# Moving the weight staging buffers to the front of on-chip memory in a one-core decoder block

## The chip, the core and the metric

The kernel runs on one core of a Trainium2 chip. A core has five engines that run side by side and wait for each other through semaphores: TensorE (PE in the profile, with its weight loads shown apart as PEld), VectorE (DVE), ScalarE (ACT), GpSimd (POOL) and SyncE (SP), which here issues nearly all DMA transfers. They share an on-chip memory, SBUF, of 128 partitions, and TensorE writes its sums to PSUM. The metric is the device time of one launch in microseconds (us), less is better. Three runs of the kernel before took 1003.03, 1003.63 and 1000.1 us, with a median of 1003.03 us.

## The reference

One decoder layer over 1024 tokens of width 1024, all in float32: a mixer (one projection to 1792 columns, split between a pooling group, a gated short convolution and sliding-window attention, then an output projection) and a gated MLP of inner width 2816 with a causal convolution of three taps, each between two RMSNorms. Cut to what matters for the time:

```python
h = rms_norm(x, norm_mix_pre[l])
proj = jnp.einsum('bsd,de->bse', h, w_in[l])                 # 1024 x 1792
u_pool, g_b, g_c, u_conv, q, k, v = jnp.split(proj, offsets, axis=-1)
y_pool = pool_mixer(u_pool, pool_w[l], pool_scale[l])
y_conv = g_b * causal_dwconv(g_c * u_conv, conv_w[l])
y_attn = swa_sink_attention(q, k, v, attn_sinks[l])
mix = jnp.einsum('bse,ed->bsd', jnp.concatenate([y_pool, y_conv, y_attn], axis=-1), w_o[l])
x = x + rms_norm(mix, norm_mix_post[l])
h = rms_norm(x, norm_ffn_pre[l])
up = causal_dwconv(jnp.einsum('bsd,df->bsf', h, ffn_w_up[l]), ffn_conv_w[l]) + ffn_conv_b[l]
gate, val = jnp.split(up, 2, axis=-1)
ff = jnp.einsum('bsf,fd->bsd', jax.nn.silu(gate) * val, ffn_w_down[l])
x = x + rms_norm(ff, norm_ffn_post[l])
```

## The kernel before

Every large product keeps float32's precision with TensorE's shorter float32r type: each operand is split into a rounded high part and a low part (what the rounding left), and `product` (L1438 to L1443) issues three matmuls for each block of 128 rows: high by high (L1441), and the two crossed ones (L1442, L1443). A full matmul has a stationary operand of 128x128 and a moving one of 128x512.

Weights go through one pipeline for the whole kernel. SyncE loads a block of 512 KB (128 partitions x 1024 floats) into one of the four slots of `wraw` (`load_in`, `load_wo`, `load_up`, `load_pair`, `load_down`, L388 to L426). ScalarE rounds it into one of two slots of `whi` (`round_weight`, L633), VectorE subtracts to make `wlo` (`low_weight`, L992), and TensorE multiplies from `whi` and `wlo`. The blocks of `w_in` and `ffn_w_up` arrive as 128-column pieces, so that one row of a transfer is 512 bytes; those of `w_o` and `ffn_w_down` arrive as whole rows of 4096 bytes. The order of everything is written out by hand, each engine with its own list and waits on semaphores.

The stages, by the time in the trace:

- 0 to 57 us: tokens are normed and transposed into `hhi` and `hlo`, with the first two blocks of the projection beside it, in matmuls of 256 columns.
- 57 to 221 us: the rest of the projection, interleaved with attention, pooling and convolution. The weight block (`whi`, `wlo`) is the stationary operand, `hhi` and `hlo` are the moving one.
- 221 to 327 us: the output projection. Its eight weight blocks come through `wraw` too, but are rounded into the place of `hhi` and `hlo` (called `wo_hi`, `wo_lo`); `mhi` and `mlo` hold the mixer's output.
- 327 to 751 us: the MLP's first product, three of the 22 channel pairs plainly, then 19 by a scheme of seven block products in place of eight (`seventh`), whose weight entries go round a ring of six slots, of which two are `whi` and `wlo`, and the others `w2hi`, `w2lo` and parts of `h2hi`, `h2lo`.
- 766 to 995 us: the MLP's last product in two passes of 512 tokens. Here the activations (`ahi`, `alo`) are stationary, and `whi` and `wlo` are the moving operand, 512 columns in a row; the last four blocks of the second pass sit in `w_tail_hi` and `w_tail_lo`.

SBUF tensors are given their addresses in the order in which `build` allocates them, each rounded up to a multiple of 32 bytes per partition. `alloc` (L85) makes one; the lines touched by the change are the list that follows it, L92 to L107. After this list every larger tensor of the kernel is laid out by stages that overlap in place (`h1`, `h2`, `h3`, `x1`, `x2_`, `x3_`). By the program's allocation table, the list begins at byte 16512 of each partition, which is 258 x 64. The small tensors from `cst` to `small` take 3744 bytes with their rounding, so `wraw` begins at 20256, `whi` at 36640, `wlo` at 44832, and `gain_a` at 53024. All four are 32 bytes past a multiple of 64. So are all large tensors behind them, since their sizes are multiples of 64.

Of the kernel before, what the change touches and what calls it, by code (L numbers as in the profile page):

```python
# [18 lines left out]
F32R = mybir.dt.float32r  # L19
# [5 lines left out]
P = 128  # L25
SEQ = 1024
DM = 1024
# [17 lines left out]
RAW = 4  # L45
SPLIT = 2
# [26 lines left out]
def build(nc, consts, x, norm_mix_pre, w_in, pool_w, pool_scale, conv_w, attn_sinks, w_o,  # L73
# [9 lines left out]
    ctx = ExitStack()  # L83
    with ctx:
        def alloc(stack, name, shape, dt=F32):  # L85
            return stack.enter_context(nc.sbuf_tensor(name, shape, dt))
# [2 lines left out]
            return ctx.enter_context(nc.semaphore(name))  # L89


        cst = alloc(ctx, "cst", [P, NC])  # L92
        par_a = alloc(ctx, "par_a", [P, 4 * NF + 8])
        par_b = alloc(ctx, "par_b", [P, 4 * NF])
# [6 lines left out]
        power = alloc(ctx, "power", [P, 1])  # L101
        neg_bias = alloc(ctx, "neg_bias", [P, NF])
        small = alloc(ctx, "small", [P, 2, 6, 4])
        wraw = alloc(ctx, "wraw", [P, RAW, DM])
        whi = alloc(ctx, "whi", [P, SPLIT, DM], F32R)
        wlo = alloc(ctx, "wlo", [P, SPLIT, DM], F32R)
        gain_a = alloc(ctx, "gain_a", [P, DM])  # L107


# [1680 lines left out]
```

How the kernel before makes its waits and increments, by code:

```python
            def buffer_free(n):  # L380
                if not isinstance(n, int) or n >= RAW:
                    sp.wait_ge(w_split, n - RAW + 1)
# [19 lines left out]
            def load_down(n, slot, k):  # L403
                if not isinstance(n, int) or n >= DOWN0 + RAW:
                    sp.wait_ge(w_split, W_SPLIT_DOWN + n - DOWN0 - RAW + 1)
                else:
                    sp.wait_ge(u_split, 4 * (SEVEN - 2 + (n - DOWN0) // 2) + 4)
                sp.dma_start(wraw[:, slot, :], ffn_w_down[0, bass.ds(k * P, P), :])\
                  .then_inc(landed[slot], 16)
# [1 line left out]
            def load_act(m, slot, k, half):  # L411
                if not isinstance(m, int) or m >= RAW:
                    sp.wait_ge(a_split, m - 1)
                sp.dma_start(act_in[:, slot, :],
                             act_dram[bass.ds(k * P, P), half * HALF:(half + 1) * HALF])\
                  .then_inc(act_landed[slot], 16)
# [1 line left out]
            def load_pair(p):  # L419
                for val in range(2):
                    n = UP0 + 2 * p + val
                    if p - 2 < PLAIN:
                        sp.wait_ge(w_split, n - RAW + 1)
                    else:
                        sp.wait_ge(u_split, 4 * (p - 2 - PLAIN) + 4)
                    sp.dma_start(wraw[:, n % RAW, :].rearrange("p (k c) -> p k c", k=KD),
                                 w_up_v[:, :, p * P + val * DFF:(p + 1) * P + val * DFF])\
                      .then_inc(landed[n % RAW], 16)
# [1079 lines left out]
            def set_free(m):  # L1508
                pe.wait_ge(*taken[m - 2])
```

## Time and profile before

| | |
|---|---|
| median of three runs | 1003.03 us |
| the profiled execution's own time | 1003.03 us |
| its span in the trace | 1001.2 us |
| TensorE busy | 983.2 us, 98% of the span |
| VectorE busy | 613.3 us, 61% |
| ScalarE busy | 407.8 us, 41% |
| GpSimd busy | 158.2 us, 16% |
| moved by DMA | 104.90 MB, 105 GB/s on average |

The profile is of one execution. What lies around its span is 1003.03 - 1001.2 = 1.8 us. "Busy" for TensorE counts time in which at least one matmul was in flight. One full matmul is shown as 389 ns long, but the next begins 227 ns after it, so the rate is read from the starts, not from the lengths. The line of 40 digits shows how busy a unit was in each fortieth of the span (9 is 90% or more); the granted TensorE clock is in tenths of full speed. The chain of waits follows the work that ended last back to the start: what stands in it is what the time is made of, and an engine that idles beside it costs nothing.

### The profile page before, as it was taken

To read this page: it belongs to the slowest core of one execution; us is meant where nothing else is said; L and a number is where in the kernel's file an instruction comes from. 1 tells how busy PE (TensorE), PEld (TensorE's weight loads), DVE (VectorE), ACT (ScalarE), POOL (GpSimd) and SP (SyncE) were. 2 spreads that over 40 slices of the span, in tenths; PEclk is the share of its full clock that TensorE was granted. 3 is DMA by queue.
4 is the path that set the end of the run, shared out by engine and by line. 5 is a ranking of instruction groups with operands and counts; after the bars stand their busy time and mean duration, and the time that the engine had idled before them with its cause. 6 is when DMAs were issued, how large, how long until landed. Compare 5 with 4: busy or idle time off the path is not lost.

```text
span 1001.2 us, 11938 instructions
## 1 busy us (share of the span) xinstructions
PE 983.2 (98%) x4580; PEld 810.0 (81%) x4580; DVE 613.3 (61%) x641; ACT 407.8 (41%) x624; POOL 158.2 (16%) x143
## 2 busy tenths in 40 slices
PE   8999999999999998999999999999999999999997
PEld 7988777777888887888888888888887888888886
DVE  4646786664555579777677677677665333344454
ACT  5525444443343335444445445445433323333342
POOL 2200000000111832332242232232200000000001
PEclk9999999999999999999999999999999999999999
DMA  6511110016223321232223223223315444455553
GB/s 221 154 49 37 43 43 22 25 61 209 85 85 104 86 84 47 80 93 86 75 79 90 84 66 102 85 64 105 105 64 191 155 139 144 157 191 197 182 175 126
DMA packets 84911, 104.90 MB, mean 105 GB/s; under 512 B 3849, under 2 KB 63489, under 8 KB 84865
## 3 DMA queue, kind: packets, MB, share of 16 engines
q1 hardware_dynamic: 84737, 104.20, 31.9%
q8 instruction: 31, 0.51, 0.2%
q14 instruction: 15, 0.12, 0.0%
q0 software_dynamic: 128, 0.07, 0.0%
HBM read 84.33 MB, written 19.92 MB: 104 GB/s over the span
## 4 chain that ended last, share of the span: by engine, by line
PE 91%; DVE 3%; DMA 2%; ACT 1%; POOL 1%; issue 1%; SPq 0%; DVEq 0%; POOLq 0%; ACTq 0%
PE ps L1441 29%; PE ps L1442 29%; PE ps L1443 29%; PE ps L1451 1%; PE ps L1549 1%; PE ps L1572 1%; DMA wraw<-in_w_in 1%; PE ps L1550 1%; PE ps L1558 1%; PE ps L1576 1%; DMA wraw<-in_w_o 1%; DMA act_in<-act_dram 0%; DVE hlo L992 0%; PE ps L1587 0%; DVE w2lo L1316 0%
## 5 line engine op out<-in xcount | busy, mean ns | idle before, releaser
L992 DVE TENSOR_TENSOR wlo<-wraw,whi 128x1024 fp32r<-128x1024 f32 x60 | 75.8, 1265 | 138.1 <-ACT whi L633 137.8
L633 ACT ACTIVATE whi<-wraw 128x1024 fp32r<-128x1024 f32 x60 | 63.4, 1058 | 173.4 <-PE ps L1443 169.3
L1441 PE MATMUL ps<-whi,ahi 128*128 128x512 f32 x320 | 124.6, 389 | 1.6 <-DVE alo L1269 1.6
L1443 PE MATMUL ps<-whi,alo 128*128 128x512 f32 x320 | 124.5, 389 | 0.0
L1442 PE MATMUL ps<-wlo,ahi 128*128 128x512 f32 x320 | 124.5, 389 | 0.0
L1441 PE MATMUL ps<-hhi,whi 128*128 128x512 f32 (+1 forms) x256 | 96.4, 376 | 2.3 <-DVE hlo L1010 2.3
L1442 PE MATMUL ps<-hlo,whi 128*128 128x512 f32 (+1 forms) x256 | 93.7, 366 | 0.0
L1443 PE MATMUL ps<-hhi,wlo 128*128 128x512 f32 (+1 forms) x256 | 93.7, 366 | 0.0
L563 POOL TENSOR_SCALAR meansq<-sumsq 128x1 f32<-128x1 f32 x28 | 7.6, 272 | 526.7 <-ACT x2b L804 241.7
L595 POOL TENSOR_TENSOR w_sums<-wraw 128x1024 f32<-128x1024 f32 x19 | 46.7, 2459 | 255.2 <-DVE h2lo L1316 103.4
L1441 PEld LDWEIGHTS ps<-whi,ahi 128*128 128x128 f32 x320 | 60.1, 188 | 14.4 <-DVE alo L1269 2.0
L1443 PEld LDWEIGHTS ps<-whi,alo 128*128 128x128 f32 x320 | 60.1, 188 | 12.6
L1442 PEld LDWEIGHTS ps<-wlo,ahi 128*128 128x128 f32 x320 | 60.1, 188 | 12.4
L1441 PE MATMUL ps<-h2hi,whi 128*128 128x512 f32 x168 | 65.5, 390 | 0.0
L1442 PE MATMUL ps<-h2lo,whi 128*128 128x512 f32 x168 | 65.4, 389 | 0.0
L1443 PE MATMUL ps<-h2hi,wlo 128*128 128x512 f32 x168 | 65.4, 389 | 0.0
L1441 PEld LDWEIGHTS ps<-hhi,whi 128*128 128x128 f32 x256 | 49.1, 192 | 10.0 <-DVE hlo L1010 2.7
L1443 PEld LDWEIGHTS ps<-hhi,wlo 128*128 128x128 f32 x256 | 49.1, 192 | 7.6
L1442 PEld LDWEIGHTS ps<-hlo,whi 128*128 128x128 f32 x256 | 49.1, 192 | 7.4 <-issue 0.5
L1441 PE MATMUL ps<-hhi,mhi 128*128 128x512 f32 x128 | 51.3, 401 | 2.2 <-DVE hlo L992 2.2
L1442 PE MATMUL ps<-hlo,mhi 128*128 128x512 f32 x128 | 50.6, 395 | 0.0
L1443 PE MATMUL ps<-hhi,mlo 128*128 128x512 f32 x128 | 50.5, 394 | 0.0
(196 smaller groups left out, 2215.8 us busy)
## 6 DMA issues: line engine op xcount, KB each, us to landing
wraw<-in_ffn_w_up SPq DMA_DIRECT2D x44, 512.0 KB, 5.1
wraw<-in_ffn_w_down SPq DMA_DIRECT2D x44, 512.0 KB, 3.4
act_dram<-yv SPq DMA_DIRECT2D x22, 512.0 KB, 2.6
act_in<-act_dram SPq DMA_DIRECT2D x42, 256.0 KB, 3.5
wraw<-in_w_in SPq DMA_DIRECT2D x14, 512.0 KB, 4.0
xin<-in_x SPq DMA_DIRECT2D x8, 512.0 KB, 4.3
wraw<-in_w_o SPq DMA_DIRECT2D x8, 512.0 KB, 3.3
xres<-in_x SPq DMA_DIRECT2D x8, 512.0 KB, 4.2
```

The costliest lines, as they stand in the source:

```text
L595: pool.tensor_tensor(w_sums[:, 0:2, :], raw[:, 0:4:3, :], raw[:, 2:3, :].broadcast_to([P, 2, HALF]), ALU.add)\
L633: act.activation(hi[:, slot, :], wraw[:, base % RAW, :], ACT.Copy)\
L992: dve.tensor_tensor(lo[:, slot, :], wraw[:, base % RAW, :], hi[:, slot, :], ALU.subtract).then_inc(w_split, 1)
L1441: pe.matmul(acc, w_hi, x_hi, start=first, stop=False, skip_group_check=looped)
L1442: pe.matmul(acc, w_hi, x_lo, start=False, stop=False, skip_group_check=looped)
L1443: return pe.matmul(acc, w_lo, x_hi, start=False, stop=last, skip_group_check=looped)
L1451: last = pe.transpose(ps[:, b + k // 4, (k % 4) * P:(k % 4 + 1) * P], rows[:, k * P:(k + 1) * P], ident)
L1549: pe.matmul(acc, q, k_hi[:, kv, keys], start=True, stop=False)
L1550: last = pe.matmul(acc, q, k_lo[:, kv, keys], start=False, stop=True)
L1558: last = pe.transpose(ps[:, 6, i * P:(i + 1) * P], prob[:, u % 2, i, :], ident)
L1572: last = pe.matmul(acc, v_tok[:, b, cols], pt_cur[:, heads, :].rearrange("p h q -> p (h q)"), start=True, stop=b == 0)
L1576: last = pe.matmul(acc, v_tok[:, b - 1, cols], pt_prev[:, heads, :].rearrange("p h q -> p (h q)"), start=False, stop=True)
```

## The change

Three allocations move from behind the small tensors to before them. Nothing else is edited: the instructions of every engine, their order and their waits are the same (PE 3665 rows, DVE 576, ACT 392, POOL 141, SP 155, with no row that differs). What differs is the byte addresses that they carry.

```diff
@@ -89,6 +89,9 @@
             return ctx.enter_context(nc.semaphore(name))
 
 
+        wraw = alloc(ctx, "wraw", [P, RAW, DM])
+        whi = alloc(ctx, "whi", [P, SPLIT, DM], F32R)
+        wlo = alloc(ctx, "wlo", [P, SPLIT, DM], F32R)
         cst = alloc(ctx, "cst", [P, NC])
         par_a = alloc(ctx, "par_a", [P, 4 * NF + 8])
         par_b = alloc(ctx, "par_b", [P, 4 * NF])
@@ -101,9 +104,6 @@
         power = alloc(ctx, "power", [P, 1])
         neg_bias = alloc(ctx, "neg_bias", [P, NF])
         small = alloc(ctx, "small", [P, 2, 6, 4])
-        wraw = alloc(ctx, "wraw", [P, RAW, DM])
-        whi = alloc(ctx, "whi", [P, SPLIT, DM], F32R)
-        wlo = alloc(ctx, "wlo", [P, SPLIT, DM], F32R)
         gain_a = alloc(ctx, "gain_a", [P, DM])
```

By the two allocation tables:

| tensor | byte before | byte after | moved by | before, past a multiple of 64 / 256 | after |
|---|---|---|---|---|---|
| `wraw` | 20256 | 16512 | -3744 | 32 / 32 | 0 / 128 |
| `whi` | 36640 | 32896 | -3744 | 32 / 32 | 0 / 128 |
| `wlo` | 44832 | 41088 | -3744 | 32 / 32 | 0 / 128 |
| `cst` | 16512 | 49280 | +32768 | 0 / 128 | 0 / 128 |
| `par_a` to `small` | 18720 to 20064 | 51488 to 52832 | +32768 | as before | as before |
| `gain_a` and all behind it | 53024 on | 53024 on | 0 | 32 / 32 | 32 / 32 |

## Rows read from the trace of the kernel before

**Rows 1.** The page's head, and the busy times of the engines

```profile
span 1001.2 us, 11938 instructions
PE 983.2 (98%) x4580; PEld 810.0 (81%) x4580; DVE 613.3 (61%) x641; ACT 407.8 (41%) x624; POOL 158.2 (16%) x143
```

**Rows 2.** The page's chain of waits, by engine

```profile
PE 91%; DVE 3%; DMA 2%; ACT 1%; POOL 1%; issue 1%; SPq 0%; DVEq 0%; POOLq 0%; ACTq 0%
```

**Rows 3.** Groups of instructions by shape: high-by-high matmuls that read whi

```profile
L1441 PE MATMUL ps<-whi,ahi 128*128 128x512 f32 x320 | 124.6, 389 | 1.6 <-DVE alo L1269 1.6
L1441 PE MATMUL ps<-hhi,whi 128*128 128x512 f32 x192 | 77.2, 402 | 0.0
...
L1441 PE MATMUL ps<-h2hi,whi 128*128 128x512 f32 x168 | 65.5, 390 | 0.0
...
L1441 PE MATMUL ps<-r_hi,whi 128*128 128x512 f32 x96 | 37.3, 389 | 0.0
...
L1441 PE MATMUL ps<-hhi,whi 128*128 128x256 f32 x64 | 19.1, 299 | 2.3 <-DVE hlo L1010 2.3
```

**Rows 4.** Timeline of PE, last product: start us, us, engine, line, operation

```profile
800.18 0.39 PE L1442 MATMUL ps<-wlo,ahi 128*128 128x512 f32 x1
...
802.90 0.39 PE L1442 MATMUL ps<-wlo,ahi 128*128 128x512 f32 x1
```

**Rows 5.** Timeline of PE, projection in a quiet stretch

```profile
59.90 0.39 PE L1441 MATMUL ps<-hhi,whi 128*128 128x512 f32 x1
...
65.79 0.39 PE L1443 MATMUL ps<-hhi,wlo 128*128 128x512 f32 x1
```

**Rows 6.** Timeline of PE, the matmuls of 256 columns

```profile
24.69 0.28 PE L1441 MATMUL ps<-hhi,whi 128*128 128x256 f32 x1
...
27.09 0.28 PE L1443 MATMUL ps<-hhi,wlo 128*128 128x256 f32 x1
```

**Rows 7.** Timeline of PE, projection behind an attention step

```profile
209.71 0.40 PE L1442 MATMUL ps<-hlo,whi 128*128 128x512 f32 x1
...
212.25 0.39 PE L1441 MATMUL ps<-hhi,whi 128*128 128x512 f32 x1
```

**Rows 8.** Chain of waits in order of time, start of the kernel

```profile
2.59 7.97 DMA wraw<-in_w_in
10.58 1.07 ACT whi L633
...
12.89 2.27 DVE hlo L1010 x2
```

**Rows 9.** Chain of waits in order of time, start of the output projection

```profile
225.40 5.89 DMA wraw<-in_w_o
...
235.83 0.43 PE ps L1441
```

**Rows 10.** DMA throughput in 40 slices, 0 to 20 us

```profile
GB/s 0 0 0 147 238 385 418 344 393 361 279 229 213 253 353 324 342 344 303 293 289 309 346 400 426 410 410 393 418 279 49 0 0 0 0 49 164 344 393 98
```

**Rows 11.** DMA throughput in 40 slices, 216 to 236 us

```profile
GB/s 0 0 0 0 0 0 0 0 0 156 344 393 238 221 254 320 164 8 123 262 393 279 107 41 262 393 393 401 279 270 388 402 354 331 341 314 292 279 279 283
```

**Rows 12.** Tile wraw: time from issue to landing of its transfers, us

```profile
DMA to landing us min/median/max: 3.1/4.0/9.8
```

**Rows 13.** Groups by shape, VectorE on operands at either address

```profile
L1114 DVE TENSOR_TENSOR pt_cur<-ps,cst 128x512 f32<-128x512 f32 x16 | 11.0, 690 | 0.9 <-PE ps L1558 0.8
...
L1424 DVE TENSOR_TENSOR ob<-ps,gain_a 128x512 f32<-128x512 f32 x8 | 5.5, 692 | 12.8 <-ACT yg L972 12.6
```

**Rows 14.** Who waited for whom on the weight pipeline, us in total, times, longest

```profile
ACT whi L633 <- PE ps L1443: 169.3, 42, 8.7
...
ACT whi L633 <- DMA wraw<-in_w_in: 4.1, 1, 4.1
```

**Rows 15.** Windows of the output projection's start: us, busy, then clock, DMA share, GB/s

```profile
234.70:238.00 3.30, 3.30 (x9) 2.55 (x8) 0.13 (x1) 2.13 (x4) 0.75 (x2) 0.50 1.11 282
239.00:242.00 3.00, 3.00 (x14) 2.45 (x14) 2.73 (x4) 1.15 (x2) 0.17 (x1) 1.00 0.34 117
```

## The prediction, made before the changed kernel ran

> **What bounds the kernel now.** I read the head of the page first: TensorE is busy for 983.2 of 1001.2 us [rows 1], and 91% of the chain of waits is its own work [rows 2]. So the time is the number of matmuls times the distance between two starts, plus a few places where something else is late. The distance comes from the timeline. In the last product twelve steps take 802.90 - 800.18 = 2.72 us, 226.7 ns each [rows 4]; in the projection 26 steps take 65.79 - 59.90 = 5.89 us, 226.5 ns each [rows 5]. Matmuls of 256 columns follow each other in (27.09 - 24.69) / 20 = 120.0 ns [rows 6]. The difference, 106.7 ns for 256 columns, is one column per cycle at 2.4 GHz, and 512 columns are 213.3 ns; so every matmul of either width pays 13.3 ns beside its columns. By the code there are 3900 full matmuls of this kind, 3900 x 226.7 = 884 us.
>
> The places where another thing ends the wait: the start, where the first weight block lands 7.97 us after its issue and the work behind it reaches TensorE at 15.2 us [rows 8], and the start of the output projection, where a block of `w_o` takes 5.89 us [rows 9]; TensorE idles there and comes back with a granted clock of 0.50 (1.2 GHz), at which it runs for about 3.3 us [rows 15]. Both transfers write `wraw`, which the change moves. Elsewhere the pipeline waits for TensorE: ScalarE's rounding sat idle 169.3 us for slots to come free, and 4.1 us, once, for a transfer [rows 14].
>
> **The change, part by part.** No instruction, order, wait or size changes. What is new is one property of three tensors: they start at a multiple of 64 bytes instead of 32 past one, and lie 3744 bytes lower relative to everything from `gain_a` on. The three keep their distances to each other, and the small tensors keep their place within a line of 256 bytes. The cost is whatever each reader and writer makes of that.
>
> *TensorE reads.* Instructions that read `whi` or `wlo` as either operand: three per row of the groups, 3 x (320 + 192 + 168 + 96 + 64) = 2520 [rows 3]. In 960 of them, those of the last product, they are the moving operand. The trace has no full matmul with an aligned operand, so I bound it from both sides. The most that can go is the whole 13.3 ns: in the 960, 12.8 us; or, if it hangs on the stationary operand, in the other 1560, 20.8 us. I take nothing, for this reason: a contiguous run of 2048 bytes that begins at 32 past a multiple of 64 touches one line of 64 bytes more than it must, while `hhi` is read as four runs of 512 bytes with the same offset, four lines more, and the 256-column form as two runs. If the excess lines cost anything, these would differ; they cost 226.7, 226.5 and (beside the columns) the same 13.3 ns [rows 4 to 6]. On the other side stands the slowest stretch with the clock at full: behind an attention step eleven starts take 212.25 - 209.71 = 2.54 us, 230.9 ns each [rows 7], 4.2 ns more. If the new addresses did that to all 2520, it would cost 10.6 us. I take nothing here either, since 0 is what both quiet rows show at their different addresses.
>
> *DMA writes into `wraw`.* Already now, transfers to tensors at 32 past a multiple of 64 run at up to 426 GB/s between 0 and 20 us [rows 10], and the 512-byte rows of `ffn_w_up` between 228 and 233 us at up to 402 GB/s [rows 11], beside transfers of whole rows. A write path that suffered from the half-line start would not come this near in both. Value: 0. Bounds by the landing times of this tile, 3.1 to 9.8 us [rows 12]: the two transfers on the chain could give back 7.97 - 3.1 + 5.89 - 3.1 = 7.7 us, and with the shorter idle time the half clock's 3.3 / 2 = 1.6 us [rows 15], together 9.3; or they could lose 9.8 - 7.97 + 9.8 - 5.89 = 5.7 us. All other transfers are covered by the idle time of ScalarE in front of its rounding [rows 14]; if that cover were gone, a late block would stand in the chain as here.
> The Trainium skill (DMA: Bandwidth & Descriptors, "How a descriptor splits into AXI transactions") counts beats of 32 bytes from the 256-byte boundary below a start, for reads; `wraw` is only written by DMA. If it held for writes it would speak against this change: a 512-byte row from 32 past a boundary is 17 beats and from 128 past it 20, a 4096-byte row 129 and 132. My estimate from that is 7.97 x 3/17 + 5.89 x 3/129 = 1.5 us more, 1004.5 us, which is inside the forecast's own range. No row here has a destination 128 past a boundary with enough traffic to test it.
>
> *VectorE, ScalarE and GpSimd on the three tensors.* The nearest pair of rows: VectorE multiplying PSUM by `cst`, which starts at a multiple of 64, took 690 ns for 128x512, and by `gain_a`, which starts 32 past one, 692 ns [rows 13]. So 2 ns of 690, 0.3%. The start has one rounding and one subtraction on the chain, together 12.89 - 10.58 = 2.3 us [rows 8]: under 0.01 us. Everything else of this kind lies in idle time.
>
> *Sum.* The profiled execution took 1003.03 us, which is also the median: 1003.03 + 0 + 0 + 0 = **1003.0 us**. The three runs before lie between 1000.1 and 1003.63 us, so about 0.5%, 5 us, is what a measurement of this kernel can tell from no change. Own range of this case: 999 to 1006 us.
>
> **The rivals.**
>
> *Faster: the constant 13.3 ns is the price of the offset.* If any half-line start costs once for each moving operand, however many runs it has, the 960 matmuls of the last product lose it, 12.8 us: 990.2 us. For it: the constant is real, it appears in every matmul whose operands are all offset, and no full matmul in the trace has aligned ones. Against it: a cost of misalignment should grow with the runs, and doesn't. Were it the stationary operand's, it would be the 1560 and 982.2 us, against which stands that the loads are the same 128 columns in all rows and run beside the matmuls; I give that 0.02 of this case's chance. It counts as faster from 5 / 960 = 5.2 ns per matmul on.
> The Trainium skill (TensorE: Matmul & The Clock Gate, "Wait — 56ns, not 53.3ns?") gives 215.7 ns from start to start for warm matmuls of 512 columns, 2.5 ns over the columns, measured in bf16. The rows here show 226.7. If the difference of 11.0 ns were the offset's, my estimate for the 960 would be 10.6 us, 992.5 us; if it belongs to float32r, nothing.
>
> *Faster in part: the two late transfers land sooner.* Up to 9.3 us, 993.7 us, most of it only if the idle time in the output projection becomes short enough for the clock to stay up. Rows 10 and 11 speak against more than a small part.
>
> *Slower: the new address conflicts with what other engines touch.* `whi` and `wlo` now have another distance to `hhi`, `h2hi`, `ahi`, `yg` and `yv`. If memory is divided by address so that TensorE's reads meet ScalarE's and VectorE's accesses at the new distance, the 2520 matmuls go from 226.7 to the 230.9 ns of rows 7: 10.6 us, 1013.6 us. It decides from 5 / 2520 = 2.0 ns per matmul, or a little under half of them disturbed. For it: a slower pace with the clock up exists. Against it: it stands only behind small matmuls of the attention, while VectorE and ScalarE are just as busy in the quiet stretches.
> The Trainium skill (SBUF — State Buffer, "Who interferes with whom") says that TensorE and ScalarE never wait for another engine's access; by it this case gives 0 and rows 7 have another cause. The quiet stretches agree, with 226.5 and 226.7 ns [rows 4, 5].
>
> **How the numbers follow.** No measurable change 0.79; the constant in whole or half 0.08 and the transfers 0.05, together 0.13 faster; conflict 0.08 slower. The likeliest case alone lies in 999 to 1006. I leave out the far parts of both other sides: below 995 lie most of the constant's 0.08 and little of the transfers' 0.05, above 1007 most of the 0.08. So 995 to 1007 holds somewhat over 8 in 10.
>
> **What would show it.** Right: the starts in the last product still 226.7 ns apart, the two transfers on the chain near 8.0 and 5.9 us, the rounding at the start still 1.07 us. Wrong on the faster side: starts below 221 ns apart between 770 and 990 us, but unchanged in the projection, where the block is stationary. Wrong on the slower side: stretches of 229 ns and more where it was 226.7, or chains with `wraw` transfers of over 9 us. A time between 998 and 1000 with unchanged starts would be the start of the output projection: a shorter idle time and no window at half clock.

## The result: 1016.49 us, slower by 1.6%

The changed kernel took 1016.49 us (median of four runs, 1015.9 to 1020.04). The profiled execution is one more, at 1017.69 us. The kernel before took 1002.0 us as the median of four runs. The ratio is 1.0157, with a 95% interval of 1.0137 to 1.0177, or 0.0157 x 1002.0 = 15.7 us. The forecast was 1003.0 us, with a range of 995 to 1007.

The page of the changed kernel says first that TensorE is the one that takes longer: 998.1 us busy against 983.2 [rows 1], while the weight loads, VectorE, ScalarE and GpSimd are busy for what they were before.

```profile
span 1015.9 us, 11938 instructions
PE 998.1 (98%) x4580; PEld 809.2 (80%) x4580; DVE 612.9 (60%) x641; ACT 407.9 (40%) x624; POOL 158.3 (16%) x143
```

The groups of instructions by shape (line, engine, operation, operands with the moving one first, shape, count, then busy us and mean ns) show which matmuls. Four that read `whi` and two that don't:

```profile
L1441 PE MATMUL ps<-whi,ahi 128*128 128x512 f32 x320 | 127.7, 399 | 0.9 <-DVE alo L1269 0.9
...
L1441 PE MATMUL ps<-hhi,whi 128*128 128x512 f32 x192 | 78.4, 408 | 0.0
...
L1441 PE MATMUL ps<-h2hi,whi 128*128 128x512 f32 x168 | 66.8, 398 | 0.0
...
L1441 PE MATMUL ps<-r_hi,w2hi 128*128 128x512 f32 x104 | 40.6, 391 | 0.9 <-ACT yg L877 0.9
...
L1441 PE MATMUL ps<-r_hi,whi 128*128 128x512 f32 x96 | 37.9, 395 | 0.0
...
L1441 PE MATMUL ps<-h2hi 128*128 128x512 f32 x76 | 29.6, 389 | 0.0
```

The four were 389, 402, 390 and 389 ns [rows 3] and are 6 to 10 ns longer; the two whose operands are both unmoved are at 391 and 389, where they were 390 and 389. The length is a model's, so the pace is read from the starts. In the timeline of PE in the projection and in the last product:

```profile
60.17 0.40 PE L1441 MATMUL ps<-hhi,whi 128*128 128x512 f32 x1
...
67.90 0.39 PE L1441 MATMUL ps<-hhi,whi 128*128 128x512 f32 x1
...
820.02 0.40 PE L1441 MATMUL ps<-whi,ahi 128*128 128x512 f32 x1
...
831.92 0.40 PE L1441 MATMUL ps<-whi,ahi 128*128 128x512 f32 x1
```

There are 33 steps between the first two rows and 51 between the last two: 7.73 / 33 = 234.2 ns and 11.90 / 51 = 233.3 ns, where it was 226.5 and 226.7 [rows 4, 5]. This is not a stretch here and there but the pace of both stages. The timeline's first matmul of the output projection, of the last product and of its tail show where the time went, in the changed kernel and then before:

```profile
224.93 0.50 PE L1441 MATMUL ps<-hhi,mhi 128*128 128x512 f32 x1
...
762.89 0.40 PE L1441 MATMUL ps<-whi,ahi 128*128 128x512 f32 x1
...
988.02 0.39 PE L1441 MATMUL ps<-w_tail_hi,a_tail_hi 128*128 128x512 f32 x1
```

```profile
221.52 0.50 PE L1441 MATMUL ps<-hhi,mhi 128*128 128x512 f32 x1
...
753.83 0.39 PE L1441 MATMUL ps<-whi,ahi 128*128 128x512 f32 x1
...
973.35 0.39 PE L1441 MATMUL ps<-w_tail_hi,a_tail_hi 128*128 128x512 f32 x1
```

By these rows the kernel is 3.4 us behind after the projection, 9.1 us at the start of the last product, and 14.7 us at its tail, which reads none of the moved tensors; 14.7 us is also the difference of the spans. The two late transfers did not move the time. In the changed kernel's chain of waits they are

```profile
2.58 7.91 DMA wraw<-in_w_in
...
228.81 5.63 DMA wraw<-in_w_o
```

against 7.97 and 5.89 us [rows 8, 9].

### The profile page after: what moved, and what is told of

Its sections match the earlier page's. It is cut to its first block, busy times and chain, and to the rows that moved or that the text cites. A ratio compares the mean times of both kernels' runs of the same rounds, so it can differ in the third digit from the quotient of the medians.

```text
span 1015.9 us, 11938 instructions
## 1 busy us (share of the span) xinstructions
PE 998.1 (98%) x4580; PEld 809.2 (80%) x4580; DVE 612.9 (60%) x641; ACT 407.9 (40%) x624; POOL 158.3 (16%) x143
## 4 chain that ended last, share of the span: by engine, by line
PE 92%; DVE 3%; DMA 2%; ACT 1%; POOL 1%; issue 1%; SPq 0%; DVEq 0%; POOLq 0%; ACTq 0%
PE ps L1441 29%; PE ps L1443 29%; PE ps L1442 29%; PE ps L1451 1%; PE ps L1549 1%; PE ps L1572 1%; DMA wraw<-in_w_in 1%; PE ps L1550 1%; PE ps L1558 1%; PE ps L1576 1%; DMA wraw<-in_w_o 1%; DMA act_in<-act_dram 0%; DVE w2lo L1316 0%; DVE hlo L992 0%; PE ps L1587 0%
## 5 line engine op out<-in xcount | busy, mean ns | idle before, releaser
L1441 PE MATMUL ps<-whi,ahi 128*128 128x512 f32 x320 | 127.7, 399 | 0.9 <-DVE alo L1269 0.9
L1443 PE MATMUL ps<-whi,alo 128*128 128x512 f32 x320 | 126.1, 394 | 0.0
L1442 PE MATMUL ps<-wlo,ahi 128*128 128x512 f32 x320 | 125.5, 392 | 0.0
L1441 PE MATMUL ps<-hhi,whi 128*128 128x512 f32 (+1 forms) x256 | 97.4, 381 | 2.0 <-DVE hlo L1010 2.0
L1443 PE MATMUL ps<-hhi,wlo 128*128 128x512 f32 (+1 forms) x256 | 94.7, 370 | 0.0
L1442 PE MATMUL ps<-hlo,whi 128*128 128x512 f32 (+1 forms) x256 | 94.7, 370 | 0.0
L1443 PEld LDWEIGHTS ps<-whi,alo 128*128 128x128 f32 x320 | 60.1, 188 | 15.5
L1441 PEld LDWEIGHTS ps<-whi,ahi 128*128 128x128 f32 x320 | 60.1, 188 | 15.1 <-DVE alo L1269 1.3
L1442 PEld LDWEIGHTS ps<-wlo,ahi 128*128 128x128 f32 x320 | 60.1, 188 | 14.5
L1441 PE MATMUL ps<-h2hi,whi 128*128 128x512 f32 x168 | 66.8, 398 | 0.0
L1443 PE MATMUL ps<-h2hi,wlo 128*128 128x512 f32 x168 | 66.5, 396 | 0.0
L1442 PE MATMUL ps<-h2lo,whi 128*128 128x512 f32 x168 | 66.5, 396 | 0.0
L1441 PEld LDWEIGHTS ps<-hhi,whi 128*128 128x128 f32 x256 | 48.8, 191 | 10.7 <-DVE hlo L1010 2.4
L1443 PEld LDWEIGHTS ps<-hhi,wlo 128*128 128x128 f32 x256 | 49.0, 191 | 8.7
L1442 PEld LDWEIGHTS ps<-hlo,whi 128*128 128x128 f32 x256 | 49.0, 192 | 8.3 <-issue 0.5
L1441 PE MATMUL ps<-hhi,mhi 128*128 128x512 f32 x128 | 51.4, 402 | 1.8 <-DVE hlo L992 1.8
L1443 PE MATMUL ps<-hhi,mlo 128*128 128x512 f32 x128 | 50.5, 395 | 0.0
L1442 PE MATMUL ps<-hlo,mhi 128*128 128x512 f32 x128 | 50.5, 394 | 0.0
```

The lines of the kernel that those rows point to most:

```text
L1441: pe.matmul(acc, w_hi, x_hi, start=first, stop=False, skip_group_check=looped)
L1442: pe.matmul(acc, w_hi, x_lo, start=False, stop=False, skip_group_check=looped)
L1443: return pe.matmul(acc, w_lo, x_hi, start=False, stop=last, skip_group_check=looped)
```

## The experiments

I call g the start address of the moving operand minus that of the weights, modulo 256 bytes. The kernel before lays all its large tensors out 32 bytes past a multiple of 256 [the table of addresses above], so there g = 0 in every large product. In the changed kernel g is 160 where `whi` and `wlo` are the weights (projection and the MLP's first product) and 96 where they are the moving operand (last product).

The theories before the first runs were a mismatch modulo 64 (M), alignment to 64 as such (A), a distance (D), and the transfers (T); for the second run also that the 13.3 ns beside the columns are the price of the offset (F). The edits of `e1_all_offset`, `e2_all_aligned` and `e13_front_in_step` are shown against the changed kernel, those of the others against the kernel before. Each kernel was run 4 to 10 times, the two without computation once; every pace is read from one profiled execution. The first four runs:

**All buffers 32 past a multiple of 64 again, but near the front** (`e1_all_offset`)

```diff
+        sinks = alloc(ctx, "sinks", [P, NH])
         wraw = alloc(ctx, "wraw", [P, RAW, DM])
...
-        sinks = alloc(ctx, "sinks", [P, NH])
```

> The changed kernel with the 32-byte tensor sinks allocated ahead of wraw, so that wraw, whi and wlo begin 32 bytes past a multiple of 64 again, as all other large tensors do, but stay near the front: 3712 bytes below their place before, in the same region as in the changed kernel. Theory M (mismatch: a matmul is slower when one of its two operands begins at a multiple of 64 and the other 32 past one): back to 1002 us, starts 226.7 ns apart in the last product. Theory A (an operand at a multiple of 64 is slow by itself): also 1002 us. Theory D (the distance to the other tensors or the region of memory matters, in steps larger than 64 bytes): stays near 1016 us, starts 234 ns apart.

Measured: 1013.39 us, ratio 1.012 (1.0103 to 1.0137). M and A fall: with every large tensor 32 bytes past a multiple of 64 it is still slow. D is left. Here g = 128 in both stages, and the pace is (64.79 - 59.68) / 22 = 232.3 ns in the projection and (824.81 - 819.70) / 22 = 232.3 ns in the last product.

```profile
59.68 0.40 PE L1443 MATMUL ps<-hhi,wlo 128*128 128x512 f32 x1
...
64.79 0.39 PE L1441 MATMUL ps<-hhi,whi 128*128 128x512 f32 x1
...
819.70 0.39 PE L1442 MATMUL ps<-wlo,ahi 128*128 128x512 f32 x1
...
824.81 0.39 PE L1443 MATMUL ps<-whi,alo 128*128 128x512 f32 x1
```

**Every large tensor at a multiple of 64** (`e2_all_aligned`)

```diff
         small = alloc(ctx, "small", [P, 2, 6, 4])
+        alloc(ctx, "pad0", [P, 8])
         gain_a = alloc(ctx, "gain_a", [P, DM])
```

> The changed kernel with 32 bytes of padding ahead of gain_a, so that every large tensor begins at a multiple of 64, as wraw, whi and wlo do. Theory M (mismatch of the two operands): back to 1002 us, 226.7 ns between starts everywhere. Theory A (a multiple of 64 is slow by itself): all 3900 full matmuls are slow, 7 to 8 ns each, so 3900 x 7.5 = 29 us over before, 1031 us. Theory F (the 13.3 ns beside the columns are the price of the offset): faster than before, up to 3900 x 13.3 = 52 us. Theory D (distance): the distance has changed by 32 bytes only, so near 1016 us.

Measured: 1012.56 us, ratio 1.0118 (1.0095 to 1.0141). None of M, A, F and D gave this: the pace is (64.85 - 59.72) / 22 = 233.2 ns in the projection, where g = 192, but (824.98 - 819.71) / 23 = 229.1 ns in the last product, where g = 64. The last 96 matmuls, between tensors that are all at multiples of 64 now but have g = 0, keep (1001.99 - 989.75) / 54 = 226.7 ns, so the 13.3 ns beside the columns are not the price of the offset either, and F falls. This run and the one before gave the idea that g itself is the variable, with a price for each value.

```profile
59.72 0.39 PE L1443 MATMUL ps<-hlo,whi 128*128 128x512 f32 x1
...
64.85 0.39 PE L1444 MATMUL ps<-hhi,wlo 128*128 128x512 f32 x1
...
819.71 0.39 PE L1443 MATMUL ps<-wlo,ahi 128*128 128x512 f32 x1
...
824.98 0.39 PE L1442 MATMUL ps<-whi,ahi 128*128 128x512 f32 x1
...
989.75 0.39 PE L1442 MATMUL ps<-w_tail_hi,a_tail_hi 128*128 128x512 f32 x1
...
1001.99 0.39 PE L1442 MATMUL ps<-w_tail_hi,a_tail_hi 128*128 128x512 f32 x1
```

**One half of the change each: only `wraw`, only `whi` and `wlo`**

```diff
+        wraw = alloc(ctx, "wraw", [P, RAW, DM])
         cst = alloc(ctx, "cst", [P, NC])
...
-        wraw = alloc(ctx, "wraw", [P, RAW, DM])
```

> The kernel before with wraw alone moved to the front, to a multiple of 64; whi and wlo keep their addresses. All theories that put the loss on TensorE's operands (M, A, D): 1002 us, since TensorE never reads wraw. Rival T (transfers or the reads of ScalarE, VectorE and GpSimd from wraw are what slowed, and TensorE's pace followed): 1016 us.

```diff
+        whi = alloc(ctx, "whi", [P, SPLIT, DM], F32R)
+        wlo = alloc(ctx, "wlo", [P, SPLIT, DM], F32R)
         cst = alloc(ctx, "cst", [P, NC])
...
-        whi = alloc(ctx, "whi", [P, SPLIT, DM], F32R)
-        wlo = alloc(ctx, "wlo", [P, SPLIT, DM], F32R)
```

> The kernel before with whi and wlo alone moved to the front, to a multiple of 64; wraw stays 32 past one. Theories M, A and D: the whole loss, 1016 us, with 234 ns between starts where whi or wlo is an operand and 226.7 ns elsewhere. Rival T (wraw): 1002 us. If part of the loss is each, between 1004 and 1014 us in both this run and the one that moves wraw alone.

Measured: 1001.7 us with only `wraw` moved, ratio 1.0004 (0.999 to 1.0017); 1018.73 us with only `whi` and `wlo` moved, ratio 1.0173 (1.0156 to 1.019). T falls. The whole loss is with `whi` and `wlo`, the operands of TensorE, and it is the same within the intervals although they lie 16 KB lower than in the changed kernel, with g the same 160 and 96.

**Moving by 256, 64 and 32 bytes.** Theory P: only g modulo 256 counts. Small tensors that stood ahead of `wraw` are allocated behind `wlo`, so that the three buffers lie lower by their size and all others stay.

```diff
-        sumsq = alloc(ctx, "sumsq", [P, 32])
-        meansq = alloc(ctx, "meansq", [P, 32])
...
         wlo = alloc(ctx, "wlo", [P, SPLIT, DM], F32R)
+        sumsq = alloc(ctx, "sumsq", [P, 32])
+        meansq = alloc(ctx, "meansq", [P, 32])
```

> The kernel before with sumsq and meansq (256 bytes together) allocated behind wlo, so that wraw, whi and wlo lie 256 bytes lower and nothing else of size moves. g is the start of the moving operand minus that of the stationary one, modulo 256. The runs so far: g = 0 (before) 226.7 ns between starts, 64 228.9 ns, 96 233.4, 128 232.3 (in both stages), 160 234.3, 192 233.1. Theory P (only g modulo 256 counts): 226.7 ns in all stages and 1002 us. Theory D (the two blocks must keep their distance to a longer period, 512 bytes or more, or to a region): some 232 to 234 ns and 1012 to 1018 us.

Measured: 1001.32 us, ratio 0.9995 (0.9979 to 1.0011), 226.7 ns in both stages. 256 bytes are a whole period.

With `sinks` and `neg_sinks` (64 bytes) in their place:

> The kernel before with sinks and neg_sinks (64 bytes together) behind wlo: wraw, whi and wlo 64 bytes lower, still 32 past a multiple of 64, as all others. Theory P: g = 64 in the projection, 228.9 ns, and g = 192 in the last product, 233.1 ns; by 960 x 6.4 + 1368 x 2.2 ns 9 us over before, 1011 us. Theory M (mismatch of the residues modulo 64): 226.7 ns and 1002 us.

Measured: 1009.38 us, ratio 1.0093 (1.0068 to 1.0118), with (64.88 - 59.61) / 23 = 229.1 ns in the projection and (824.92 - 819.79) / 22 = 233.2 ns in the last product. The two stages swap the paces that they had with all tensors at multiples of 64, as g = 64 and g = 192 have swapped. That the residues modulo 64 all agree here, and it is slow, ends M once more.

```profile
59.61 0.39 PE L1443 MATMUL ps<-hhi,wlo 128*128 128x512 f32 x1
...
64.88 0.39 PE L1442 MATMUL ps<-hlo,whi 128*128 128x512 f32 x1
...
819.79 0.40 PE L1442 MATMUL ps<-wlo,ahi 128*128 128x512 f32 x1
...
824.92 0.40 PE L1443 MATMUL ps<-whi,alo 128*128 128x512 f32 x1
```

With `sinks` alone (32 bytes):

> The kernel before with sinks (32 bytes) behind wlo: wraw, whi and wlo 32 bytes lower, at a multiple of 64 and of 256. Theory P leaves g = 32 and 224 open, between their neighbours: about 228 ns in the projection (g = 32, between 226.7 and 228.9) and 230 ns in the last product (g = 224, between 233.1 and 226.7), 1007 us. Theory N (any g other than 0 costs about the same): 232 to 234 ns in both, 1014 us.

Measured: 1015.9 us, ratio 1.0149 (1.0129 to 1.0169), 233.2 to 233.3 ns in both stages. That the pace is slow at a small shift fits N, and the 229.1 ns of g = 64 fits only P, whose smooth course between the values doesn't hold: 32 bytes cost more than 64. The guess for this run was 9 us too low.

**Moving by 16 bytes**

```diff
-        whi = alloc(ctx, "whi", [P, SPLIT, DM], F32R)
-        wlo = alloc(ctx, "wlo", [P, SPLIT, DM], F32R)
+        w_pair = alloc(ctx, "w_pair", [P, 4 + 2 * SPLIT * DM], F32R)
+        whi = w_pair[:, 4:4 + SPLIT * DM].rearrange("p (s c) -> p s c", s=SPLIT)
+        wlo = w_pair[:, 4 + SPLIT * DM:].rearrange("p (s c) -> p s c", s=SPLIT)
```

> The kernel before with whi and wlo in one tensor behind 16 unused bytes, and everything from gain_a on 32 bytes higher: g = 16 in the projection and 240 in the last product, and operands that no longer begin at multiples of 32. Theory P with a smooth course: 227 to 229 ns, 1003 to 1007 us. Theory N: 232 ns and 1014 us. Theory U (the unit of the conflict is 32 bytes or more, so that 16 bytes change nothing): 226.7 ns and 1002 us.

Measured: 1010.22 us, ratio 1.0069 (1.0037 to 1.0101), its runs spread from 1004.48 to 1012.63. In the profiled one, of 1010.22 us, the projection has (64.83 - 59.80) / 22 = 228.6 ns, the MLP's first product, with g = 16 too, (348.47 - 339.63) / 39 = 226.7 ns, and the last product is the slowest seen, (824.82 - 819.62) / 22 = 236.4 ns. It is asymmetric: what costs nearly nothing with the weights 16 bytes on costs 10 ns with the moving operand there. Why two of the six runs took under 1005 us stays open, since their traces were not kept.

```profile
339.63 0.39 PE L1442 MATMUL ps<-h2hi,w_pair 128*128 128x512 f32 x1
...
348.47 0.39 PE L1442 MATMUL ps<-h2hi,w_pair 128*128 128x512 f32 x1
...
819.62 0.40 PE L1443 MATMUL ps<-w_pair,ahi 128*128 128x512 f32 x1
...
824.82 0.40 PE L1444 MATMUL ps<-w_pair,alo 128*128 128x512 f32 x1
```

**Only `whi` moved, by 96 bytes**

```diff
-        neg_bias = alloc(ctx, "neg_bias", [P, NF])
...
         whi = alloc(ctx, "whi", [P, SPLIT, DM], F32R)
+        neg_bias = alloc(ctx, "neg_bias", [P, NF])
         wlo = alloc(ctx, "wlo", [P, SPLIT, DM], F32R)
```

> The kernel before with neg_bias (96 bytes) allocated between whi and wlo: wraw and whi lie 96 bytes lower, wlo keeps its place. Theory P (the pace is a function of g, the start of the moving operand minus that of the weights being loaded, modulo 256, about 234 ns for g = 96 and 160): slow where whi takes part, 226.7 ns where wlo does. It also tells which pair meets: in the last product the moving operands come as whi, wlo, whi (L1441, L1442, L1443). If a moving operand meets the weights loaded for the matmul behind it, the step that follows L1442, whose moving operand is wlo, keeps 226.7 ns and the two others take 233 to 234. In the projection the weights come as whi, whi, wlo: then the step in which wlo is loaded is the one that starts with L1442. About two thirds of the loss, 1011 to 1012 us. Rival E (what counts is the distance to what other engines touch at the time): no such pattern by line.

Measured: 1011.64 us, ratio 1.009 (1.007 to 1.011). The amount fits, two thirds of a loss; the projection runs at (64.83 - 59.75) / 22 = 230.9 ns and the last product at (824.81 - 819.70) / 22 = 232.3 ns. The pattern by line does not come out: in the last product the steps that begin with L1441, L1442 and L1443 are 230.0, 233.3 and 233.3 ns on average, and none keeps 226.7. By its expectation that speaks for E, and the run does not tell which weight load meets which moving operand; the next run decides on E.

**TensorE alone.** All computation is left out; two tensors hold rows of x, and TensorE runs groups of 48 matmuls, each at its own g (`m` and `s` are the bytes by which moving operand and weights are moved):

```python
def at(n, m, s):
    i, j = s // 4 + P * (n % 4), m // 4 + HALF * (n % 2)
    return ps[:, n % 2, :], st[:, i:i + P], mv[:, j:j + HALF]
...
for n in range(48):
    pe.matmul(*at(n, 160, 0), start=True, stop=True)  # group 11
```

> A kernel that leaves out the whole computation: it loads 256 rows of x, rounds them into two tensors mv and st, and then TensorE runs groups of 48 full matmuls in float32r with the moving operand from mv and the stationary one from st, nothing else running; its output holds rows of x. Each group has its own line and its own g: 0, 16, 32 up to 256 bytes, then 4, 8 and 12, then four groups with both operands moved by 16, 32 and 128 bytes together (g = 0) and by 32 with g = 32, and g = 0 again. Theory P: the paces of the decoder kernel appear here without any other engine: 226.7 ns for g = 0 and 256 and wherever both move together, about 229 for 64, 232 for 128, 234 for 96 and 160, 233 for 32 and 192. Rival E (other engines' accesses are needed): 226.7 ns or less in all groups. Rival O (it takes an order of operands that only the kernel has): other values than in the kernel, but not the same for all groups.

The trace's timeline over the last 31 matmuls of a group gives one merged row: start us, us, engine, line, operation, count. The length is thirty steps and one matmul of 0.39 us, so the row of L120 is (7.19 - 0.39) / 30 = 226.7 ns. Shown are g = 0, 32, 64, 128, 160, 240 and 256 and, last, both operands moved by 128 bytes together:

```profile
25.54 7.19 PE L120 MATMUL ps<-mv,st 128*128 128x512 f32 x31
...
47.87 7.40 PE L126 MATMUL ps<-mv,st 128*128 128x512 f32 x31
...
70.27 7.26 PE L132 MATMUL ps<-mv,st 128*128 128x512 f32 x31
...
115.14 7.37 PE L144 MATMUL ps<-mv,st 128*128 128x512 f32 x31
...
137.75 7.42 PE L150 MATMUL ps<-mv,st 128*128 128x512 f32 x31
...
194.44 7.50 PE L165 MATMUL ps<-mv,st 128*128 128x512 f32 x31
...
205.77 7.19 PE L168 MATMUL ps<-mv,st 128*128 128x512 f32 x31
...
273.06 7.20 PE L186 MATMUL ps<-mv,st 128*128 128x512 f32 x31
```

All groups, the moving operand m bytes and the weights 0 bytes past a multiple of 128, steps of the last 31 matmuls in ns:

| m = g | 0 | 16 | 32 | 48 | 64 | 80 | 96 | 112 | 128 |
|---|---|---|---|---|---|---|---|---|---|
| ns | 226.7 | 231.9 | 233.4 | 230.0 | 228.9 | 231.1 | 233.3 | 231.1 | 232.3 |

| m = g | 144 | 160 | 176 | 192 | 208 | 224 | 240 | 256 |
|---|---|---|---|---|---|---|---|---|
| ns | 233.3 | 234.2 | 233.3 | 233.3 | 234.7 | 233.3 | 236.7 | 226.7 |

Every pace of the decoder kernel at a multiple of 32 stands here to within 0.2 ns: 228.9 for 64, 233.3 for 32, 96, 192 and 224, 232.3 for 128, 234.2 for 160, and 236.7 for a moving operand at 240. Nothing else ran, so E falls: the price is between TensorE's own two reads. Where both operands move together, by 32 or 128 bytes, it is 226.7 again; by 16 bytes it is 233.3 although g = 0, so a start off the multiples of 32 costs by itself. That 0 and 32 bytes past are alike shows once more that a multiple of 64 as such brings nothing. The other groups: 236.7, 233.3 and 230.0 ns with the moving operand 4, 8 and 12 bytes on, and 233.4 with it 64 and the weights 32 bytes on, as for g = 32 in the table.

The paces are averages of steps that repeat in a fixed order. At g = 64 three steps of 226, 229 and 231 or 232 ns go round, at g = 160 seven between 231 and 238. And g = 0 needs a start-up: behind the small matmul that stands between two groups, the last group of the rows above begins with steps of 224 to 236 ns and reaches 226.7 after ten of them; the other groups with g = 0 do so after five to eleven. Its 2nd to 13th matmul:

```profile
269.39 2.93 PE L186 MATMUL ps<-mv,st 128*128 128x512 f32 x12
```

That is (2.93 - 0.39) / 11 = 230.9 ns, to the digit what the prediction's rows 7 show behind an attention step.

**What the price depends on**

```python
def full(n, m, s, w=P, cols=HALF):
    i, j = s // 4 + P * (n % 4), m // 4 + HALF * (n % 2)
    return ps[0:w, n % 2, 0:cols], st[:, i:i + w], mv[:, j:j + cols]

def w64(n, m, s):
    return full(n, m, s, w=64)
...
for n in range(48):
    pe.matmul(*w64(n, 160, 0), start=True, stop=True)  # group 4
```

> A kernel that leaves out the whole computation, as the stream before: TensorE alone in groups of 48 matmuls, each group with its own line; the output holds rows of x. Groups 1 and 2: full float32r matmuls with g = 0 and 160, 226.7 and 234.2 ns. Theory L (the price of g is paid while the weight load and the moving operand are read together): with 64 weight columns (groups 3 and 4) the price of g = 160, 7.5 ns, shrinks to about half, with 32 (groups 5 and 6) to a quarter, and with a moving operand of 256 columns (groups 7 and 8) it stays or is hidden as in the decoder. Rival C (the price is paid once per matmul whatever is loaded): 7.5 ns in all of them. Groups 9 and 10 read the moving operand as four runs of 512 bytes: 226.7 and about 234 ns, as in the projection. Groups 11 and 12 keep the moving operand in place and put the weights 16 and 240 bytes on (g = 240 and 16): 236.7 and 231.9 ns if only g counts, other values if the residue of each operand modulo 32 counts too. Group 13: both 4 bytes on, g = 0. Groups 14 to 17: bfloat16 with g = 0, 160, 32 and 8: about 216 ns in all if the effect is one of 4-byte operands, a difference by g if not.

Measured, in ns from start to start:

| form | g = 0 | g = 160 |
|---|---|---|
| full, moving operand in one run | 226.7 | 234.2 |
| full, moving operand in four runs of 512 bytes | 226.7 | 234.2 |
| 64 weight columns | 230.0 | 231.5 |
| 32 weight columns | 231.7 | 230.8 |
| moving operand of 256 columns | 120.0 | 117.3 |
| bfloat16, full | 215.8 | 215.8 |

With the moving operand in place and the weights 16 bytes on it is 233.3, and with them 240 on 226.7, so it takes more than g to say the price off the multiples of 32; both 4 bytes on gives 233.3, bfloat16 at g = 32 gives 215.8 and at g = 8 216.7. The rows for full float32r at g = 160, for 256 columns at both, and for bfloat16 at g = 160:

```profile
49.40 7.42 PE L145 MATMUL ps<-mv,st 128*128 128x512 f32 x31
...
103.33 3.88 PE L160 MATMUL ps<-mv,st 128*128 128x256 f32 x31
...
109.16 3.80 PE L163 MATMUL ps<-mv,st 128*128 128x256 f32 x31
...
182.91 6.85 PE L184 MATMUL ps<-mb,sb 128*128 128x512 bf16 x31
```

Neither L nor C holds. The price of g = 160 does shrink with the weight load, 7.5, 1.5, -0.9 ns, which would fit a meeting of two reads; but at g = 0 a shorter load makes the stream slower, 226.7 to 231.7, so g = 0 with a full load looks like a favourable rhythm rather than the absence of a conflict. With 256 columns g = 160 is the faster one. Bfloat16 shows nothing of it.

**The changed kernel, put in step**

```diff
+        sinks = alloc(ctx, "sinks", [P, NH])
+        neg_sinks = alloc(ctx, "neg_sinks", [P, NH])
+        neg_bias = alloc(ctx, "neg_bias", [P, NF])
         wraw = alloc(ctx, "wraw", [P, RAW, DM])
```

(and the three lines taken out below)

> The changed kernel with sinks, neg_sinks and neg_bias (160 bytes together) allocated ahead of wraw: the three buffers stay near the front, 3584 bytes below their place before, which is 14 x 256, so that g = 0 again. Theory P: 226.7 ns in all stages and 1001 to 1003 us, no different from before. Rival R (being near the front, or ahead of cst, costs something by itself): over 1006 us.

Measured: 1001.67 us, ratio 0.9997 (0.998 to 1.0014). The whole loss is recovered, with the buffers still at the front, and R falls. No version here is faster than the kernel before beyond its interval: it has g = 0 in every large product, and no other g tried is faster for full float32r matmuls.

**The sum from the stream's table.** 1368 full matmuls have `whi` or `wlo` as weights (576 + 504 + 288) and 960 as moving operand. g is given for weights, then moving operand; the last column is the ratio's excess over 1 times the median of the kernel before:

| kernel | g | sum, us over before | measured |
|---|---|---|---|
| changed | 160, 96 | 1368 x 7.5 + 960 x 6.6: 16.6 | 15.7 |
| only whi, wlo | 160, 96 | 16.6 | 17.3 |
| near front, 32 past | 128, 128 | 2328 x 5.6: 13.0 | 12.0 |
| all at 64 | 192, 64 | 1368 x 6.6 + 960 x 2.2: 11.1 | 11.8 |
| 32 bytes | 32, 224 | 2328 x 6.6: 15.4 | 14.9 |
| 64 bytes | 64, 192 | 1368 x 2.2 + 960 x 6.6: 9.3 | 9.3 |
| only whi, two thirds | 96, 160 | 912 x 6.6 + 640 x 7.5: 10.8 | 9.0 |
| 16 bytes | 16, 240 | 1368 x 0 + 960 x 10.0: 9.6 | 6.9 |
| 256 bytes; in step | 0, 0 | 0 | -0.5; -0.3 |

Every sum lies inside the 95% interval of its run; the widest, 3.7 to 10.1 us, is that of 16 bytes. There the price of 0 for the weights is from the stream's 226.7 ns with the moving operand in place and the weights 240 bytes on.

## Why the prediction was wrong

**The step that failed is "TensorE reads".** It saw that 2520 instructions read the moved tensors, bounded the loss at 10.6 us, and then took 0. The term was 15.7 us. Two things were wrong in it. The argument by excess lines tested whether the offset of an operand costs by itself, at one relative position only, and it said nothing on relative position. And "0 is what both quiet rows show at their different addresses" was not so: the operands of rows 4, 5 and 6 all start 32 bytes past a multiple of 256. The trace of before holds no matmul of this kind with g other than 0, so its steady 226.7 ns could not bear the weight put on it. The bound was too small as well: 4.2 ns from rows 7, where the full prices are 6.6 and 7.5 ns. And rows 7 were no sample of a conflict: the stream has the same 230.9 ns behind a small matmul at g = 0 with no other engine at work, so they show how that rhythm starts up.

**The slower rival came nearest.** It had the right 2520 instructions, the right sign and the decision point of 2.0 ns (7.5 and 6.6 measured), and gave 1013.6 us where 1016.49 came. So its time was near partly by luck: it took its price from rows 7, which show something else, and its mechanism was wrong. It put the conflict between TensorE and ScalarE or VectorE, and argued against itself that those are as busy in quiet stretches. The stream without other engines shows that TensorE's own two operands are enough. The Trainium skill (SBUF — State Buffer, "Who interferes with whom") says that TensorE never waits for another engine's access. The runs agree with it as far as they go, 226.7 ns at g = 0 with the other engines at work and without them, and rows 7 did have another cause. It does not follow that TensorE cannot be slow by address, and 0.08 for that was too little. Of the 2520, the 192 with 256 columns lose nothing: 120.0 ns before and (26.90 - 24.52) / 20 = 119.0 in the changed kernel.

**The faster rival** (the 13.3 ns as the price of the offset) fell. With everything at multiples of 64, matmuls at g = 0 stay at 226.7 ns, and so does the stream with both operands at multiples of 128. The bfloat16 groups run at 215.8 ns, so the further 226.7 - 215.8 = 10.9 ns go with float32r. The Trainium skill (TensorE: Matmul & The Clock Gate, "Wait — 56ns, not 53.3ns?") has 215.7 ns from start to start for warm matmuls of 512 columns, and the trace agrees for bfloat16.

**Transfers: right.** The two on the chain took 7.91 and 5.63 us against 7.97 and 5.89, and `wraw` moved alone gives a ratio of 1.0004. The other transfers did not slow down either. The page's median from issue to landing, for the two kinds that come in rows of 512 bytes, before and then in the changed kernel:

```profile
wraw<-in_ffn_w_up SPq DMA_DIRECT2D x44, 512.0 KB, 5.1
...
wraw<-in_w_in SPq DMA_DIRECT2D x14, 512.0 KB, 4.0
```

```profile
wraw<-in_ffn_w_up SPq DMA_DIRECT2D x44, 512.0 KB, 4.9
...
wraw<-in_w_in SPq DMA_DIRECT2D x14, 512.0 KB, 3.8
```

So the prediction's estimate of 1.5 us from the Trainium skill (DMA: Bandwidth & Descriptors, "How a descriptor splits into AXI transactions"), made by taking a rule for reads as if it held for writes, is not borne out: by it these transfers would be 3/17 longer.

**Other engines: right.** VectorE 612.9 us against 613.3, ScalarE 407.9 against 407.8; the rounding at the start still 1.07 us.

**The signs.** The slower sign ("stretches of 229 ns and more where it was 226.7") is what the trace showed, in every stage whose full matmuls have a moved operand. The range was too narrow: its upper end of 1007 us was set by chances and lay below the slower rival's own 1013.6.

## What to carry to other kernels

In a float32r stream of full matmuls, lay out the tensors that feed TensorE so that moving operand and weights start at the same place modulo 256 bytes and at a multiple of 32; a small tensor allocated ahead of one of them cost 0.9 to 1.5% of this kernel, which is bound by such matmuls, and the move to the front up to 1.7%, with no instruction changed. When a change only moves addresses, ask of each steady number in the trace which relative positions it was measured at; a number that never varied is no evidence that it cannot. If nothing in the trace varies it, the unknown term's bound belongs in the range at full width.

## What the runs showed of the hardware that I had not expected

- The pace of full float32r matmuls depends on the relative start of the two operands in SBUF: 226.7 ns in step, 228.9 to 234.2 ns at other multiples of 32 bytes, with a period of 256, and up to 236.7 with the moving operand 4 or 240 bytes on. It needs no other engine. The Trainium skill (TensorE: Matmul & The Clock Gate, "Step-by-step: what each phase is for") says that the weights have a read port of their own and that loading the next ones takes no read bandwidth from the running matmul. For bfloat16 at multiples of 32 bytes the runs show nothing against it; for float32r the start of the weights relative to the moving operand changes the pace by up to 10 ns, and the measurements decide.
- Being in step is not simply the lack of a conflict: 32 weight columns at g = 0 run at 231.7 ns, slower than 128 columns at 226.7, and 256 moving columns are faster out of step, 117.3 against 120.0 ns.
- The fast pace at g = 0 has a start-up: in every such group of the stream the first five to eleven steps behind the small matmul take 224 to 236 ns, in one group 230.9 ns on average over eleven, with no other engine at work. The decoder shows the same 230.9 ns behind attention [rows 7].
- Bfloat16 has 215.8 ns at g = 0, 32 and 160 alike, and 216.7 at 8.
- What inside TensorE or SBUF makes the period of 256 bytes, and which weight load meets which moving operand, was not settled; the run with only `whi` moved was to tell the second and showed no clean pattern. That the two operands meet in reading is an inference from what the pace depends on; no run observes the reads themselves.
